# Merging the two products of a triangular-inverse level across head groups in an RWKV-7 stage

## What was changed

Ten `g` and ten `t` steps of a turn become eleven steps `h0` to `h10`. Step `hn` issues the T products of group step n - 1 and the G products of group step n, head by head: two T matmuls (rows c into columns c) and then two G matmuls. G now goes from rows c into the columns of the other chunk, so the four matmuls of a head use the four quarters of the array. G therefore lands in PSUM with the chunks swapped, and ScalarE brings it back with two copies of 64 partitions instead of one of 128. One step waits for what both of its halves need. The eleven steps are spread over the turn, no longer in pairs, and the projection steps, A2, X1 and U1 are shifted around them.

```diff
         TURN = [("S0", 1), ("A1a", 2), ("S1", 1), ("A3c", 1), ("A3d", 1), ("A1c", 2), ("W2", 1), ("X0", 0), ("A3z", 1),
-                *side("La", "w0", "p0", "p1", "ad0"), *inv("g0", "g1"), ("U0", 0), *side("w1"),
-                ("A1b", 2), ("A1t", 2), *inv("t0", "t1"), ("D0", 0), *side("w2", "Nb"), ("A1u", 2), *side("p2", "p3"),
-                ("A1d", 2), *inv("g2", "g3"), ("A2a", 2), ("A2m", 2), *side("p4", "w3", "LW"), ("A2s", 2), ("A3x", 2),
-                ("X1", 0), *inv("t2", "t3"), ("U1", 0), ("A2f", 2), *side("ad1"), ("I0", 2), *inv("g4", "g5"),
-                ("A2k", 2), ("A3a", 2), *side("gq"), ("D1", 0), ("A2g", 2), *side("p5", "p6", "Ta"), *inv("t4", "t5"),
-                *side("p7", "Ea", "Lb", "Ca"), ("A2v", 2), ("Yv", 0), ("Yu", 0), ("A3e", 2), ("A3f", 2), *inv("g6", "g7"),
-                ("PL", 3), *side("Qa"), ("A2b", 2), ("OUT1", 0), *side("p8", "p9"), *inv("t6", "t7"), *side("ad2", "Tb"),
-                ("OUT2", 0), *inv("g8", "g9"), *side("ad3", "AL", "Cb", "p10", "v0", "p11", "p12"), *inv("t8", "t9"),
-                *side("v1", "Na"), ("OUT3", 0), *side("p13", "p14", "v2", "p15", "Eb", "Qb", "v3"),
-                *side(*(f"r{n}" for n in range(NROW)))]
+                *side("La", "w0", "p0", "p1", "ad0"), ("h0", 1), ("U0", 0), *side("w1"), ("A1b", 2), ("h1", 1), ("A1t", 2),
+                ("D0", 0), *side("w2", "Nb"), ("A1u", 2), *side("p2"), ("h2", 1), ("A1d", 2), ("A2a", 2), 
+                *side("p3"), ("h3", 1), ("A2m", 2), *side("p4"), ("X1", 0), *side("w3", "LW"), ("A2s", 2), ("A3x", 2),
+                ("h4", 1), ("A2f", 2), ("U1", 0), *side("p5", "ad1"), ("I0", 2), ("h5", 1), ("A2k", 2), ("A3a", 2),
+                *side("gq"), ("D1", 0), ("A2g", 2), *side("p6"), ("h6", 1), *side("p7", "Ta", "Ea", "Lb", "Ca"),
+                ("A2v", 2), ("Yv", 0), ("Yu", 0), ("A3e", 2), ("h7", 1), ("A3f", 2), ("PL", 3), *side("Qa"), ("A2b", 2),
+                ("OUT1", 0), *side("p8", "p9"), ("h8", 1), *side("ad2", "Tb", "p10"), ("OUT2", 0), ("h9", 1),
+                *side("ad3", "AL", "Cb", "p11", "v0", "p12"), ("h10", 1), *side("v1", "Na"), ("OUT3", 0),
+                *side("p13", "p14", "v2", "p15", "Eb", "Qb", "v3"), *side(*(f"r{n}" for n in range(NROW)))]
...
-                    elif step[0] == "g":
-                        n = int(step[1])
+                    elif step[0] == "h":
+
+                        n = int(step[1:])
                         if n < QN:
                             pe.wait_ge(w2_ready.sem, w2_ready.this(i, 1))
-                        else:
-
+                        elif n < NINV:
                             pe.wait_ge(tw_upd.sem, tw_upd.this(i, n + 1 - QN))
+                        if n:
+                            pe.wait_ge(gt_ready.sem, gt_ready.this(i, n))
                         for m in range(QH):
-                            h = n % QN * QH + m
-                            for c in CHUNK:
-                                mm = pe.matmul(bk[4 + n % QN][c, m * C:(m + 1) * C], sc[p][c, h, 0, :], tm[c, h, :],
-                                               start=True, stop=True)
-                        mm.then_inc(gt_done.sem, 1)
-                    elif step[0] == "t":
-                        n = int(step[1])
-
-                        pe.wait_ge(gt_ready.sem, gt_ready.this(i, n + 1))
-                        for m in range(QH):
-                            h = n % QN * QH + m
-                            for c in CHUNK:
-                                pair = (wm[p][c, h, :], gt[c, h, :])
-                                last = n // QN == LEVELS - 1
-                                mm = pe.matmul(bk[6 + n % QN][c, m * C:(m + 1) * C], pair[last], pair[not last],
-                                               start=True, stop=True)
-                        mm.then_inc(tgt_done.sem, 1)
+                            out = slice(m * C, (m + 1) * C)
+                            if n:
+                                h = (n - 1) % QN * QH + m
+                                for c in CHUNK:
+                                    pair = (wm[p][c, h, :], gt[c, h, :])
+                                    last = (n - 1) // QN == LEVELS - 1
+                                    t = pe.matmul(bk[6 + (n - 1) % QN][c, out], pair[last], pair[not last],
+                                                  start=True, stop=True)
+                                if m == QH - 1:
+                                    t.then_inc(tgt_done.sem, 1)
+                            if n < NINV:
+                                h = n % QN * QH + m
+                                for c, other in (CHUNK, CHUNK[::-1]):
+                                    g = pe.matmul(bk[4 + n % QN][other, out], sc[p][c, h, 0, :], tm[c, h, :],
+                                                  start=True, stop=True)
+                                if m == QH - 1:
+                                    g.then_inc(gt_done.sem, 1)
...
-                    elif step[0] == "g":
-                        n = int(step[1])
+                    elif step[0] == "h" and int(step[1:]) < NINV:
+                        n = int(step[1:])
                         hs = slice(n % QN * QH, (n % QN + 1) * QH)
                         act.wait_ge(gt_done.sem, gt_done.this(i, n + 1))
 
                         act.wait_ge(tgt_done.sem, tgt_done.this(i, n + 1 - QN) if n >= QN
                                     else tgt_done.last(i, NINV + n + 1 - QN))
-                        act.copy(gt[:, hs, :], bk[4 + n % QN][:, 0:QH * C].rearrange("p (h n) -> p h n", h=QH)
-                                 ).then_inc(gt_ready.sem, 1)
+                        for c, other in (CHUNK, CHUNK[::-1]):
+                            ev = act.copy(gt[c, hs, :], bk[4 + n % QN][other, 0:QH * C].rearrange("p (h n) -> p h n", h=QH))
+                        ev.then_inc(gt_ready.sem, 1)
...
-                    elif step[0] == "t":
-                        n = int(step[1])
+                    elif step[0] == "h" and step != "h0":
+                        n = int(step[1:]) - 1
                         lv = n // QN
```

More of the change, by code:

```diff
@@ L828, in block_mix @@
         side = lambda *names: [(n, SIDE) for n in names]
-        inv = lambda *names: [(n, 1) for n in names]
         TURN = [("S0", 1), ("A1a", 2), ("S1", 1), ("A3c", 1), ("A3d", 1), ("A1c", 2), ("W2", 1), ("X0", 0), ("A3z", 1),
-                *side("La", "w0", "p0", "p1", "ad0"), *inv("g0", "g1"), ("U0", 0), *side("w1"),
-                ("A1b", 2), ("A1t", 2), *inv("t0", "t1"), ("D0", 0), *side("w2", "Nb"), ("A1u", 2), *side("p2", "p3"),
-                ("A1d", 2), *inv("g2", "g3"), ("A2a", 2), ("A2m", 2), *side("p4", "w3", "LW"), ("A2s", 2), ("A3x", 2),
-                ("X1", 0), *inv("t2", "t3"), ("U1", 0), ("A2f", 2), *side("ad1"), ("I0", 2), *inv("g4", "g5"),
-                ("A2k", 2), ("A3a", 2), *side("gq"), ("D1", 0), ("A2g", 2), *side("p5", "p6", "Ta"), *inv("t4", "t5"),
-                *side("p7", "Ea", "Lb", "Ca"), ("A2v", 2), ("Yv", 0), ("Yu", 0), ("A3e", 2), ("A3f", 2), *inv("g6", "g7"),
-                ("PL", 3), *side("Qa"), ("A2b", 2), ("OUT1", 0), *side("p8", "p9"), *inv("t6", "t7"), *side("ad2", "Tb"),
-                ("OUT2", 0), *inv("g8", "g9"), *side("ad3", "AL", "Cb", "p10", "v0", "p11", "p12"), *inv("t8", "t9"),
-                *side("v1", "Na"), ("OUT3", 0), *side("p13", "p14", "v2", "p15", "Eb", "Qb", "v3"),
-                *side(*(f"r{n}" for n in range(NROW)))]
+                *side("La", "w0", "p0", "p1", "ad0"), ("h0", 1), ("U0", 0), *side("w1"), ("A1b", 2), ("h1", 1), ("A1t", 2),
[7 more added lines that the diff above has]
+                *side("p13", "p14", "v2", "p15", "Eb", "Qb", "v3"), *side(*(f"r{n}" for n in range(NROW)))]
         def run(front, back, beside):
```

## The program it belongs to

```python
def step(S, inp):
    r_t, w_t, k_t, v_t, kk_t, a_t = inp
    sa = jnp.einsum('bhvk,bhk->bhv', S, -kk_t)
    S = (S * w_t[:, :, None, :]
         + sa[..., None] * (kk_t * a_t)[:, :, None, :]
         + v_t[..., None] * k_t[:, :, None, :])
    return S, jnp.einsum('bhvk,bhk->bhv', S, r_t)
```

## Where the time went without the edit

| what | value |
|---|---|
| time, median of 3 runs | 1408.96 us (1403.78 to 1409.55) |
| profiled execution, its own time | 1410.68 us |
| its span, slowest core / all cores | 1407.7 us / 1391.7 to 1407.7 us |
| PE busy, whole span | 1264.8 us (90%) |
| DVE / ACT / POOL busy, whole span | 818.4 (58%) / 574.2 (41%) / 290.8 us (21%) |
| line 1189, all G products | 2560 matmul records, from 383.5 to 984.2 us |
| line 1385, all copies of G | 160 copies, 57.6 us |

### Its profile

How to read it: one execution, slowest core, us unless ns; L and a number is a source line. 1 busy time by engine, 2 the same in 40 slices (tenths; PEclk the granted TensorE clock), 3 DMA queues, 4 the chain that set the end, 5 groups by cost and what they waited for, 6 DMA issues and landing times. The chain is left out here.

```text
span 1407.7 us, 34747 instructions; the slowest of 8 cores (1391.7 to 1407.7 us)
## 1 busy us (share of the span) xinstructions
PE 1264.8 (90%) x14387; PEld 1108.2 (79%) x14387; DVE 818.4 (58%) x1482; ACT 574.2 (41%) x1352; POOL 290.8 (21%) x336
## 2 busy tenths in 40 slices
PE   3399999996799999999999999999857897899997
PEld 2399999996588888888888887777636786799996
DVE  4644333211477777776666666676566884655554
ACT  1265455422444344443333333242215883454442
POOL 3522621000333333222211111220220420000000
PEclk9999999998899999997999999999888998899999
DMA  6587436511555544431644444423369983365550
GB/s 188 174 217 243 153 128 192 187 45 33 173 161 170 174 141 124 129 119 58 232 142 142 142 142 152 151 78 139 122 140 246 214 203 124 119 204 185 180 180 30
DMA packets 164003, 213.84 MB, mean 152 GB/s; under 512 B 10172, under 2 KB 134102, under 8 KB 162166
## 3 DMA queue, kind: packets, MB, share of 16 engines
q1 hardware_dynamic: 163846, 211.63, 49.9%
HBM read 163.53 MB, written 48.07 MB: 150 GB/s over the span
## 5 line engine op out<-in xcount | busy, mean ns | idle before, releaser
L512 PE MATMUL p_m<-p_uth,p_whi 128*128 128x256 f32 (+3 forms) x688 | 198.7, 289 | 13.6 <-DVE p_utl L620 13.1
L512 PE MATMUL p_m<-p_utl,p_whi 128*128 128x256 f32 (+3 forms) x688 | 197.7, 287 | 0.0
L512 PE MATMUL p_m<-p_uth,p_wlo 128*128 128x256 f32 (+3 forms) x688 | 197.4, 287 | 0.0
L1273 PE MATMUL r_b<-f_whi,f_uth 128*128 128x512 f32 x288 | 131.4, 456 | 16.8 <-DMA f_utl<-scratch_ul 12.3
L512 PEld LDWEIGHTS p_m<-p_uth,p_whi 128*128 128x128 f32 (+2 forms) x688 | 124.2, 181 | 16.1 <-DVE p_utl L620 13.2
L512 PEld LDWEIGHTS p_m<-p_uth,p_wlo 128*128 128x128 f32 (+2 forms) x688 | 124.3, 181 | 2.2
L512 PEld LDWEIGHTS p_m<-p_utl,p_whi 128*128 128x128 f32 (+2 forms) x688 | 124.2, 181 | 2.2
L1385 ACT COPY r_gt<-r_b 128x256 f32<-128x256 f32 x160 | 57.6, 377 | 149.2 <-PE r_b L1189 145.3
L1274 PE MATMUL r_b<-f_wlo,f_uth 128*128 128x512 f32 x288 | 116.3, 404 | 0.0
L1275 PE MATMUL r_b<-f_whi,f_utl 128*128 128x512 f32 x288 | 116.2, 404 | 0.0
L1189 PE MATMUL r_b<-r_tm,r_sc 64*64 64x64 f32 x2560 | 99.9, 224 | 13.8 <-DVE r_wm L1548 8.0
(11 more groups left out here) (310 smaller groups left out, 3037.7 us busy)
## 6 DMA issues: line engine op xcount, KB each, us to landing
m_raw<-in_w_mlp SPq DMA_DIRECT2D x32, 1024.0 KB, 6.1
f_uth<-scratch_uh SPq DMA_DIRECT2D x36, 512.0 KB, 5.2
f_utl<-scratch_ul SPq DMA_DIRECT2D x36, 512.0 KB, 5.8
r_adas<-in_w_ada SPq DMA_DIRECT2D x16, 1024.0 KB
adarow<-in_w_in SPq DMA_DIRECT2D x30, 512.0 KB, 6.7
scratch_prw<-p_stage SPq DMA_DIRECT2D x77, 128.0 KB, 2.1
p_xs<-in_x SPq DMA_DIRECT2D x8, 1024.0 KB, 6.7
scratch_uh<-p_uth SPq DMA_DIRECT2D x8, 1024.0 KB, 9.8
```

Of the source, the lines that this page charges most:

```text
L512: mm = pe.matmul(out, w(wp, k), by_tile(up)[:, blocks, k, :], start=(k == 0 and a == 0), stop=(k == KT - 1 and a == 2), skip_group_check=True)
L1273: pe.matmul(fbk[:, :], uth[:, b, k, :], whi[:, k, :], start=(k == 0), stop=False)
```

## Timing with the edit

New time over old: 0.985, so faster.

The changed kernel takes 1386.48 us (median of 4 runs, 1385.38 to 1388.00) against 1406.74 us before (median of 4 runs, one more than in the table above, 1403.78 to 1409.55): a ratio of 0.985, 95% interval 0.982 to 0.988. It is 20 us faster, clear of the noise; 40 us were forecast, and the range of the forecast holds the time. The gain is 1.5%. Under 2% a kernel counts as the same here, so by that measure the outcome is the one to which the forecast gave a chance of 0.05, and not the 0.91 of "faster".

A forecast was written before the change was run, and what follows sets the result against it. The prediction took TensorE to bound the mixing stage: 4.2 us less a turn, 67 us over 16 turns, less about 27 us of stalls, net 40 us. It predicted 1369 us, range 1346 to 1393.

The forecast's parts named there:

- TensorE was the bound of the stage: Mixing stage, 470 to 540 us: TensorE busy all 70.00 us, VectorE 50.49, ScalarE 28.02, so shorter matmul issue shortens the stage.
- A turn loses 4.2 us of products: G and T products of a turn: ten pairs, 10.8 us, become nine full and two half steps, 6.6 us.
- 27 us come back, all of them as stalls: Steps waiting for the step just before: stalls of 1.5 to 2 us a turn, mostly h6 to h9, about 27 us.
- ScalarE's two copies would just fit: Two G copies take about 1.0 us between steps, where TensorE has 1.2 to 2.8 us of other work.
- The strongest other side, eleven hand-overs as the bound, 1430 us: Each step waits about 0.5 us more behind VectorE's queue, 5.5 us a turn against 4.2 saved; slower had chance 0.04.

## Afterwards

### Why the prediction was right in its range and had twice the gain

The terms used here: a turn is the work on one of the stage's 16 tiles of tokens, timed on TensorE from the first score product of one tile to that of the next, and given as the mean or the usual value of the cores. In key turns (2 to 7) the projection beside makes keys, which gives VectorE and ScalarE more to do; in value turns (10 to 13) it makes values. A level step is one of h0 to h10.

**The cause, stated outright.** The kernel became 20 us faster (1406.7 to 1386.5 us) because the T and G products of two head groups now run in all four quarters of the array at once: they take 4.1 us less of TensorE's time in a turn of 36.9 us. With everything as changed but both products kept in the two diagonal quarters, and G brought back in one copy, the kernel took 1416.9 us, against 1409.9 us for the kernel before that was run beside it, so the four quarters are the whole gain. It is not the 66 us that 16 turns of 4.1 make. Over fifteen whole turns the products lost 62.3 us, and 21.1 us came back as idle time of TensorE, mostly ahead of the shortened steps that now wait for VectorE. Another 18.4 us came back as longer products of other kinds, 14.8 of them projection products in more, smaller groups.

**TensorE was the bound of the stage: right.** Leaving half of the modulation sums out of the kernel before freed 4.7 us of VectorE in 70 and left a steady turn at 36.9 us, TensorE at 70.00 of 70.

**A turn loses 4.2 us of products: right.** The forecast took the rate of the score products, which already used four quarters, 15.5 ns a record, and 0.6 us a full step. Measured: 32 records started in 0.46 us, 0.62 us to the next product, and 10.69 to 6.58 us of products a turn, 4.1 less. The Trainium skill, TensorEngine Tiling (Array Packing), section Tiling Modes, says that the 64 x 64 configuration gives four tiles, and that different tiles can load weights and multiply in parallel; the trace agrees: 32 records take 0.62 us to the next product in four quarters, and 1.08 us in two.

**27 us come back, all of them as stalls: the step that failed.** 42 us came back. Of the 66 us of products saved over the 16 turns, the mixing stage kept 24 (671.3 to 647.2 us). A turn got 0.9 us shorter in the key turns (36.9 to 36.0) and 3.0 us shorter in the value turns (36.5 to 33.5). The stalls themselves were forecast near their size; what failed is that the sum left every other product at its old length.

- *The longer products, which the forecast put at nothing: 18.4 us over fifteen turns.* The projection products took 1.0 us more in a key turn and 0.8 us in a value turn, the U products 0.2. The old order had eight groups of projection products in a turn, the new one eleven. Within a group one starts every 0.23 us; the first one keeps the next waiting 0.34 us and the last one holds the 64 x 64 step back 0.32 us. So a group costs about 0.2 us at its ends, three more of them 0.6. With the eleven steps in two quarters, nearly free of stalls, these products took 13.20 us a key turn against 12.41 before, 0.8 more, and the turn 37.7 against 36.9. So the order costs this whatever the steps take; that it is the ends of the groups, and not something else in the order, is read from these spacings and not tested. The Trainium skill, TensorEngine Tiling (Array Packing), section Tiling Modes, also says that changing the tiling mode drains TensorE. The 0.1 us more at each change would fit that, but no run here separates it from other costs of the change.
- *Waiting for VectorE: 1.96 us before level steps in a key turn and 0.16 before U, but nothing more than before in a value turn (0.40 us against 0.47).* The forecast said 1.5 to 2 us in every turn, which is right for the key turns and too much for the value turns. TensorE's idle time of all kinds grew by 12.9 us in the six key turns, by 1.3 in the four value turns and by 6.9 in the other five, 21.1 in all. The forecast named VectorE's queue and the steps h6 to h9, which is where 2.0 us of a key turn's 2.35 stood (counted with the tail that each wait hides in the matmul before it; 0.38 more stood at h3). What it did not do is walk the queue. A single pair of modulation multiply-adds stood between the update of one step and that of the next and took 2.83 us there, 1.05 us elsewhere. With that pair moved to where VectorE was waiting anyway, a key turn fell from 36.0 to 34.9 us with no work removed; with the sums left out it was 34.9 us too. So about 1.1 of the 2.35 us was the place of one small job, not VectorE's load. What makes up the rest was read from the trace (norms, squares and feature products ahead of the updates for h3, h8 and h9) and not tested. In a value turn neither run gained anything: the 0.3 us before h7 went, and TensorE waited 0.43 us for VectorE ahead of a projection product instead.

**ScalarE's two copies would just fit: right.** They doubled to 117.5 us in all and cost nothing in a key turn: with one copy in their place it stayed at 36.0 us. A value turn was at most 0.3 us shorter with one copy. TensorE's matmuls waited twice for the copies in the whole stage.

**The strongest other side, eleven hand-overs as the bound, 1430 us: not reached, but its mechanism is part of what came back.** In key turns 78% of the saving was gone. The rival needed 0.5 us more at each of eleven steps; a key turn had 1.07 at one, 0.2 to 0.5 at four, none at six, and a value turn 0.4 in all.

**From turns to the kernel's time.** The mean of the eight cores' spans fell by 24.7 us, the slowest core's time by 20.3. The slowest core after has two turns at the change of projection weights of 45.4 and 39.5 us where the median core has 38.8 and 35.4, with a granted clock of 0.80 from 610 to 680 us; in other executions such turns fall on other cores. So a change worth 5 us of the stage, like the moved sums, is seen in the turns and in the mean of the cores (1375.1 to 1368.3 us), and hardly in the slowest core's time (1386.5 us, 0.985 of the kernel before, and 1385.7 us, 0.981 of it, with intervals that overlap).

### What to carry to other kernels

When the bound engine's steps in a dependent chain get shorter, price the chain anew: lay the helper engine's queue out between one step's result and the next step's start, with the durations that its jobs have at that very place, and not by its busy share (VectorE at 72 to 78% looked idle enough, and one job of 2.83 us took a quarter of the gain of a key turn away). Then move what is in the way to a place where that queue waits; it cost nothing here. And price the new order itself: splitting groups of full-array products to spread small-tile steps cost 0.7 to 0.8 us a turn here for three more groups, which a run of the new order with the old steps shows at once.

### What the runs showed of the hardware

- 64 x 64 float32 products in all four quarters start every 15 ns or so (a record; 32 in 0.46 us). In the two diagonal quarters 32 records take 1.08 us with the entry counted, 34 ns each; in four, counted the same way, 0.62 us. It makes no difference whether the four are one product's parts (the scores, 15.5 ns) or two products of different head groups.
- The same multiply-add of 128 x 256 takes 0.48 us alone, and two of them took 2.83 us while GpSimd ran two operations of 1.28 us on 128 x 512. The Trainium skill, SBUF — State Buffer, section "SBUF: two separate sides", says that a VectorE operation with two SBUF inputs and a GpSimd operation that reads SBUF take turns at one pair of ports, each for a whole instruction. The trace agrees for these four: the multiply-adds ended at about 500.64 and 502.08 us, each 0.3 us after one of GpSimd's, which ended at 500.36 and 501.80. It does not agree for a GpSimd operation on 128 x 8, which is recorded at 1.64 us and beside which two multiply-adds took 1.04 us as ever:

```profile
509.91 1.64 POOL L1081 TENSOR_TENSOR f_rsq<-f_rsq,mhalf 128x8 f32<-128x8 f32 x1
...
510.32 1.04 DVE L1649 SCALAR_TENSOR_TENSOR r_adac<-r_adas,silc,r_adac 128x256 f32<-128x256 f32 x2
```

- A ScalarE copy out of PSUM of 64 partitions x 256 takes 367 ns on the mean, one of 128 partitions x 256 takes 377 ns: splitting it by partitions nearly doubles it.
